# Column sums of squared latents: one ordinary-f32 product replaced by a rounded high and low pair

### Which function is being tuned?

```python
def rms_norm(x, g):
    x32 = x.astype(jnp.float32)
    y = x32 * lax.rsqrt(jnp.mean(jnp.square(x32), axis=-1, keepdims=True) + RMS_EPS)
    return (y * g.astype(jnp.float32)).astype(x.dtype)

qb = (rms_norm(cq, q_norm_g) @ w_uq).reshape(B, Lp, B_HEADS, B_NOPE + B_ROPE)
kvb = (rms_norm(ckv, kv_norm_g) @ w_ukv).reshape(B, Lp, B_HEADS, B_NOPE + B_V)
```

### What was edited?

The ones become an F32R tile, filled through its f32 view. After each copy of a latent, ACT waits for the copy and writes its Square, rounded, into `cqh` or `ckh`. VectorE squares the copy as before, then waits for its own square and for ACT's and writes the difference, rounded, into `cql` or `ckl`. At `SS` TensorE multiplies the ones with the high and with the low squares, both in F32R and accumulated, twice as many products as before. The counts that it waits for on `squared` double.

```diff
-        ones = sb("ones", [P, P])
+        ones = sb("ones", [P, P], F32R)
...
+        sq_high = sem("sq_high")
...
-            for buf, value in ((identb[:, :], 0.0), (causal[:, :], 0.0), (ci[:, :], 0.0), (ones[:, :], 1.0),
+            for buf, value in ((identb[:, :], 0.0), (causal[:, :], 0.0), (ci[:, :], 0.0), (ones[:, :].bitcast(F32), 1.0),
...
                         act.activation(cq_t[:, n, :], bank, ACT.Copy).then_inc(job_act, 1)
+                        act.wait_ge(job_act, BY_ACT[j + 1])
+                        act.activation(cqh[:, n, :], cq_t[:, n, :], ACT.Square).then_inc(sq_high, 1)
                     elif kind == "ckv":
-                        act.activation(ckv_t[:, 264 * m:264 * m + 264], bank[:, 0:264], ACT.Copy).then_inc(job_act, 1)
+                        s = slice(264 * m, 264 * m + 264)
+                        act.activation(ckv_t[:, s], bank[:, 0:264], ACT.Copy).then_inc(job_act, 1)
+                        act.wait_ge(job_act, BY_ACT[j + 1])
+                        act.activation(ckh[:, s], ckv_t[:, s], ACT.Square).then_inc(sq_high, 1)
...
                         dve.tensor_tensor(cq_sq[:, n, :], cq_t[:, n, :], cq_t[:, n, :], ALU.mult).then_inc(squared, 1)
+                        dve.wait_ge(squared, 2 * n + 1)
+                        dve.wait_ge(sq_high, n + 1)
+                        dve.tensor_tensor(cql[:, n, :], cq_sq[:, n, :], cqh[:, n, :].bitcast(F32),
+                                          ALU.subtract).then_inc(squared, 1)
...
                         dve.tensor_tensor(ckv_sq[:, s], ckv_t[:, s], ckv_t[:, s], ALU.mult).then_inc(squared, 1)
+                        dve.wait_ge(squared, 4 + 2 * m + 1)
+                        dve.wait_ge(sq_high, 2 + m + 1)
+                        dve.tensor_tensor(ckl[:, s], ckv_sq[:, s], ckh[:, s].bitcast(F32),
+                                          ALU.subtract).then_inc(squared, 1)
...
-                        pe.wait_ge(squared, 2)
+                        pe.wait_ge(squared, 4)
                         for c in range(2):
-                            last = pe.matmul(ps_s[:, 0:NQ], ones[:, :], cq_sq[:, c, :], start=c == 0, stop=c == 1)
+                            for x in (cqh, cql):
+                                last = pe.matmul(ps_s[:, 0:NQ], ones[:, :], x[:, c, :], start=c == 0 and x is cqh,
+                                                 stop=c == 1 and x is cql)
                     else:
-                        pe.wait_ge(squared, 4)
+                        pe.wait_ge(squared, 8)
                         for m in range(2):
-                            last = pe.matmul(ps_s[:, 512 + 512 * m:776 + 512 * m], ones[:, :],
-                                             ckv_sq[:, 264 * m:264 * m + 264], start=True, stop=True)
+                            for x in (ckh, ckl):
+                                last = pe.matmul(ps_s[:, 512 + 512 * m:776 + 512 * m], ones[:, :],
+                                                 x[:, 264 * m:264 * m + 264], start=x is ckh, stop=x is ckl)
```

### What does the profiler show before the change?

The page is one execution under the profiler, slowest core; times in us unless marked ns, Lnnn a source line. Parts: engine busy times, 40 slices in busy tenths (PEclk is TensorE's granted clock), DMA queues, the critical chain, the costliest instruction groups (busy, mean ns, idle before and its releaser), DMA issues.

```text
span 344.5 us, 6116 instructions
## 1 busy us (share of the span) xinstructions
PE 325.1 (94%) x2147; PEld 273.5 (79%) x2147; DVE 225.5 (65%) x584; ACT 171.7 (50%) x378; POOL 184.8 (54%) x171
## 2 busy tenths in 40 slices
PE   0799999999999999999999999999999999999990
PEld 0488977878787888887787889797878897998990
DVE  6762221259966799987875975557677765554586
ACT  4764544344533355565434564657677752722221
POOL 4341899968422252255422569497748371560462
PEclk9999999999999999999999999999999999999997
DMA  7464333228423131201400223132333210140023
GB/s 276 169 198 162 122 124 123 76 73 269 172 66 118 38 98 65 70 16 55 137 3 15 63 67 150 39 118 92 94 92 95 63 52 12 61 124 0 3 97 148
DMA packets 11566, 32.87 MB, mean 95 GB/s; under 512 B 2392, under 2 KB 2392, under 8 KB 11536
## 3 DMA queue, kind: packets, MB, share of 16 engines
q1 hardware_dynamic: 8944, 27.08, 23.5%
q10 hardware_dynamic: 2592, 5.40, 5.2%
HBM read 29.83 MB, written 4.81 MB: 101 GB/s over the span
## 4 chain that ended last, share of the span: by engine, by line
PE 82%; DVE 10%; issue 3%; ACT 2%; DMA 1%; DVEq 0%; ACTq 0%; SPq 0%
PE ps_j L1258 48%; PE ps_o L1508 6%; PE ps_t L1258 6%; PE ps_s L1455 5%; PE ps_s L1459 3%; PE ps_j L1310 2%; PE ps_t L1478 2%; PE ps_s L1426 2%; PE ps_t L1483 2%; DVE iw L1077 1%; DMA res<-in_x 1%; PE ps_j L1330 1%; PE ps_j L1321 1%; PE ps_j L1326 1%; DVE tmp L1053 1%
## 5 line engine op out<-in xcount | busy, mean ns | idle before, releaser
L556 POOL TENSOR_TENSOR wl<-raw,wh 128x1024 fp32r<-128x1024 f32 (+2 forms) x33 | 77.7, 2360 | 70.2 <-ACT wh L563 69.7
L1258 PE MATMUL ps_j<-hh,wh 128*128 128x512 f32 (+2 forms) x216 | 75.6, 350 | 0.1
L1258 PE MATMUL ps_j<-hl,wh 128*128 128x512 f32 (+2 forms) x216 | 74.7, 346 | 0.0
L1258 PE MATMUL ps_j<-hh,wl 128*128 128x512 f32 (+2 forms) x216 | 74.5, 345 | 0.0
L686 POOL TENSOR_SCALAR pr<-pr,rden 128x528 f32<-128x528 f32 (+1 forms) x64 | 35.1, 567 | 53.1 <-DVE rden L1138 53.1
L1258 PEld LDWEIGHTS ps_j<-hh,wh 128*128 128x128 f32 (+1 forms) x216 | 40.3, 186 | 6.4 <-issue 1.0
L1258 PEld LDWEIGHTS ps_j<-hh,wl 128*128 128x128 f32 (+1 forms) x216 | 40.3, 187 | 5.1
L1258 PEld LDWEIGHTS ps_j<-hl,wh 128*128 128x128 f32 (+1 forms) x216 | 40.3, 186 | 5.2 <-issue 0.2
L563 ACT ACTIVATE wh<-raw 128x1024 fp32r<-128x1024 f32 (+2 forms) x35 | 36.0, 1040 | 0.1
L696 POOL TENSOR_TENSOR bm<-bias,mask 128x144 f32<-128x144 f32 (+3 forms) x32 | 25.5, 829 | 0.0
L879 ACT ACTIVATE pr<-ps_s,mn 128x528 f32<-128x528 f32 (+3 forms) x32 | 16.9, 539 | 14.6 <-DVE mn L1124 14.6
(11 more groups left out here) (270 smaller groups left out, 805.6 us busy)
## 6 DMA issues: line engine op xcount, KB each, us to landing
raw<-in_weights SPq DMA_DIRECT2D x37, 512.0 KB, 3.6
bias_by_distance<-bias_vector ACTq DMA_DIRECT2D x1, 2624.0 KB, 13.3
bias<-bias_by_distance ACTq DMA_DIRECT2D x8, 264.0 KB, 3.3
res<-in_x SPq DMA_DIRECT2D x4, 512.0 KB, 5.0
out<-res SPq DMA_DIRECT2D x3, 512.0 KB, 2.6
pt<-in_ln_emb_g SPq DMA_DIRECT2D x1, 512.0 KB, 5.4
pt<-in_ln_emb_b SPq DMA_DIRECT2D x1, 512.0 KB, 6.3
q_b<-qpe ACTq DMA_DIRECT2D x8, 64.0 KB, 2.0
```

The source lines that it names most:

```text
L556: eng.tensor_tensor(ring_of(False, b), raw_of(b), ring_of(True, b).bitcast(F32), ALU.subtract).then_inc(done, 1)
L1258: last = pe.matmul(dst, a, b, start=n == 0 and part[0], stop=n == count - 1 and part[1])
```

### What were the times without the change?

| what | us |
|---|---|
| median of 3 runs | 345.96 |
| the runs | 345.98, 345.96, 344.85 |
| the profiled execution, its own time | 346.34 |
| its span (first to last instruction) | 344.50 |
| TensorE busy | 325.1 |
| VectorE busy | 225.5 |
| ScalarE busy | 171.7 |
| GpSimd busy | 184.8 |

### What was predicted before the run?

TensorE was taken to bound the kernel up to 71 us; -0.79 for query latents and -0.39 for key latents sum to -1.18, all else covered, so 345.96 - 1.18 = 344.8 us, range 343.6 to 346.1.

### Did it help?

The edit hardly moved the run time (-0.4%).

Over 22 runs of each, the changed kernel takes 344.73 us (343.66 to 346.27) and the kernel before 346.01 (344.75 to 346.79); the ratio is 0.996, 95% interval 0.9949 to 0.9971. That is 1.28 us less, where 1.18 was forecast.

A forecast was written before the change was run, and what follows sets the result against it.

The forecast's parts named there:

- What bounds the kernel: Up to 71 us TensorE sets the pace; the later turn through ACT and VectorE starts when TensorE gets there.
- TensorE, -0.79 and -0.39: Column sums at the rounded pitch: query latents 0.93 us against 1.72, key latents 0.50 against 0.89.
- Rival (E): Products with the ones miss the rounded rate because of how the ones are filled: 2.61 us more, 348.6; chance 0.02.
- The cast of block 3: ACT's weight cast for kk, queued behind two copies and two Squares: 1.25 us later, covered by 1.2 us before TensorE reads.
- POOL's lag: POOL's low parts of the weight blocks run 0.85 to 1.65 us late, absorbed at its wait at 64.76.
- The held subtraction: VectorE's last key-latent subtraction meets POOL's addition and ends near 42.2 instead of 38.3; the kk remainders end at 43.1.
- The cover of 1.1 us: Slack between VectorE's kk remainders ending at 43.1 and TensorE's qi block 0 needing that PSUM bank at 44.21; costed at nothing.
- Rival (D): Square on ACT needs another table, a load of 1.28 us before the first Square: 345.0; chance 0.04.
- Rival (A): The changed kernel lands lower, as one of three earlier runs lay 1.1 us below the others: 343.7; chance 0.20.
- (B): One more POOL operation holds the second key subtraction, delaying TensorE's qi block 0: +0.16 us, 346.1; chance 0.10.
- (C): Part of the saving disappears after the first 100 us where queues meet: half back 345.4, all 346.0; chance 0.08.
- the case "same": A change of the whole time under 0.5%, 1.7 us, can't be told from none; chance 0.75.

### Why was the prediction right?

- **What bounds the kernel.** Right. The turn of the chain through VectorE moved as a whole with TensorE's arrival, and the wait at index head 4 is 0.33 us as in the earlier trace rows.
- **TensorE, -0.79 and -0.39.** Measured -0.78 and -0.41; 1.19 in the stretch against 1.18. The pitch of the projections carried over to products with ones. Rival (E) falls with it.
- **ACT.** The cast of block 3 was forecast 1.25 later and came 1.13 later. The two copies and two Squares took as long as forecast, but the cast started 0.09 us before the second Square ended (31.41 against 31.50), where it had been put 0.05 after it. The low part ended at 34.35, TensorE's first reader was at 35.76: cover 1.4 us instead of 1.2.
- **POOL's lag.** Forecast 0.85 to 1.65; block 4's low part came 0.98 later relative to the ckv block (5.62 against 4.64 us). It was absorbed before block 11, where POOL waits for ACT 1.01 us: at 69.94 by the list above.
- **VectorE.** The held subtraction was forecast to end at 42.2 and the remainders at 43.1, on the time scale of before; plus the 1.51 us of start-up they ended at 42.20 and 42.99. The cover of 1.1 us measured 1.2.
- **The rule of the Trainium skill** ("SBUF — State Buffer", section "SBUF: two separate sides"), that VectorE with two SBUF inputs and a reading GpSimd operation exclude one another: the trace agrees, with 0.43 and 2.51 us for one instruction, and 5.05 for two. That POOL is held in turn shows only in its operations of 2.57 to 2.60 us, into which a VectorE operation with two SBUF inputs reaches some 0.3 us; the others here take 2.39 to 2.47.
- **Rival (D)** falls: no table load before the first Square.
- **Rival (A)** read a lower level into one of three runs and put the median of after on it, 343.7, with a chance of 0.20. The median was 344.73, so this did not happen; but the lower level is not refuted. Of the 22 runs of before five lie from 344.75 to 345.01 and the next at 345.45; of those of after six lie from 343.66 to 343.86, the next at 344.29. The two groups of the table are about as far apart, 1.15 us from the slowest of one to the fastest of the other, and the start of the transposes blurs them in the times. In the profiles it is the start-up that differs: from the read-out of gate block 1 to the end all twelve lie between 273.5 and 273.7 us. The profile of after happens to be of the fast group and that of before of the slow one, which is where 1.36 of the 2.5 us between them come from. Over 22 runs of each kernel this evens out as far as the interval of the ratio shows.
- **Rivals (B) and (C)** didn't occur. A stall like that of (B) lay one 0.43 us instruction away, at three times the price that (B) was given.
- **Chances.** The size, 0.4%, lies under the bound of 0.5%, as the case "same" had it. That such a change can't be told from none was too strong: over 22 runs its interval, 0.9949 to 0.9971, excludes no change.

### What carries over to other kernels?

Where a chain turns from a busy engine to another, ask what started the turn: here it moved with TensorE, so 1.2 us saved between 42 and 51 us came through to the end, within the 0.2 us by which the rest scatters. An ordinary-f32 product costs nearly four rounded ones (0.86 against 0.232 us), so a high and a low product at half the price pay as soon as the splitting finds idle time on the other engines; what must be checked is each queue's cover, above all VectorE's operations with both inputs in SBUF next to POOL's. If the sums may be rounded, the low product can go too: 0.68 us more. And to judge a change of 0.3%, measure a stretch between two events of the trace; the whole time carries the start-up's scatter.

### What was not expected?

- Without early products TensorE runs at the 1.2 GHz pitch until somewhere between 16.4 and 20.3 us, and the ckv block is reached 16.3 to 17.8 us after the first transpose, against 15.7 at the fast pitch. Keeping it busy from 1.5 us on with 36 unused products brought the changed kernel to 343.55 us, 2.6 below the kernel before (ratio 0.9931), about half of it the change's own. Its six runs lie within 0.84 us (343.42 to 344.26), the twelve of the change run again within 1.95; six are too few to say how much of the scatter is gone. With 21 products and an idle spell of 1.4 us in between the granted clock fell back to 0.50 and nothing was won. The product count is not tuned, and the versions with 21 and with 36 differ in the number of products as well as in the idle spells. The fastest of the versions run has the same 36 products and the rounded squares alone, without their low parts: 343.07 us.
- In the profiles without early products the granted clock reads 1.00 also where the pitch is slow (four transposes in 0.85 us, against 0.44 later). There the pitch tells the level, the clock column doesn't. Why it drops at another moment from one execution to the next, and in two groups, stays open.
